# A mixture of experts: items of 32 slots on four column tiles of TensorE, weights loaded expert by expert

**Profile.** One profiled execution on the slowest core, in us unless ns is written; L12 is line 12 of the kernel. 1 busy time (PEld: TensorE's weight loads), 2 busy tenths in 40 slices (PEclk: granted clock), 3 DMA queues, 4 the chain that ended last, 5 costly groups with the idle time before them and its releaser, 6 DMA issues. The chain is left out here.

```text
span 2724.4 us, 33615 instructions
## 1 busy us (share of the span) xinstructions
PE 2519.5 (92%) x12943; PEld 1538.4 (56%) x12944; DVE 1060.0 (39%) x2210; ACT 369.6 (14%) x743; POOL 43.4 (2%) x64
## 2 busy tenths in 40 slices
PE   6998999999999799997999889998999999987998
PEld 2444333333333233336878758777876887855876
DVE  1233121121221121224381248746996443244433
ACT  2122111111111111111121210011002000131001
POOL 0000000000000000000000000000100000000000
PEclk8998999999999899998989999999999999998999
DMA  8603999999997799998434359754997553140443
GB/s 330 261 10 138 427 429 428 428 429 428 428 429 334 336 429 429 428 409 315 148 117 158 120 196 347 273 179 141 378 382 273 197 165 108 69 155 26 153 160 102
DMA packets 188019, 728.24 MB, mean 267 GB/s; under 512 B 9758, under 2 KB 103292, under 8 KB 159156
## 3 DMA queue, kind: packets, MB, share of 16 engines
q1 hardware_dynamic: 168324, 651.29, 61.2%
q0 software_dynamic: 19632, 76.09, 7.1%
HBM read 726.30 MB, written 1.05 MB: 267 GB/s over the span
## 5 line engine op out<-in xcount | busy, mean ns | idle before, releaser
L1496 PE MATMUL bank<-experts_raw,experts_xs 128*64 128x512 f32 x2112 | 472.7, 596 | 18.7 <-DMA experts_raw<-in_w_up 15.2
L1496 PEld LDWEIGHTS bank<-experts_raw,experts_xs 128*64 128x64 f32 x2112 | 147.0, 137 | 334.3 <-issue 289.3
L2379 PE MATMUL bank<-big,ffn_actT 128*128 128x512 f32 x704 | 309.1, 592 | 0.0
L1496 PE MATMUL bank<-experts_raw,tiled_act_s 128*64 128x512 f32 x1056 | 241.4, 602 | 52.1 <-DMA experts_raw<-in_w_down 50.8
L1795 PE MATMUL bank<-hT,ring 128*128 128x256 f32 x1024 | 224.7, 383 | 3.2 <-DMA ring<-in_w_in 2.1
L1795 PEld LDWEIGHTS bank<-hT,ring 128*128 128x128 f32 x1024 | 196.6, 192 | 32.1 <-issue 5.0
L2379 PEld LDWEIGHTS bank<-big,ffn_actT 128*128 128x128 f32 x704 | 130.5, 190 | 148.3 <-issue 148.3
L1630 DVE COPY tiled_spread<-bank 128x256 f32<-128x256 f32 x33 | 14.0, 425 | 441.2 <-PE bank L1532 441.2
L1496 PEld LDWEIGHTS bank<-experts_raw,tiled_act_s 128*64 128x64 f32 x1056 | 71.3, 138 | 200.3 <-issue 123.2
L2254 PEld LDWEIGHTS bank<-hT,big 128*128 128x128 f32 x1408 | 165.2, 193 | 18.3 <-issue 18.3
L2254 PE MATMUL bank<-hT,big 128*128 128x128 f32 x1408 | 166.3, 277 | 0.0
(11 more groups left out here) (479 smaller groups left out, 2645.1 us busy)
## 6 DMA issues: line engine op xcount, KB each, us to landing
experts_raw<-in_w_gate SPq DMA_DIRECT2D x64, 2048.0 KB, 23.7
experts_raw<-in_w_up SPq DMA_DIRECT2D x64, 2048.0 KB, 25.1
experts_raw<-in_w_down SPq DMA_DIRECT2D x64, 2048.0 KB, 25.5
big<-in_ffn_w_gu SPq DMA_DIRECT2D x88, 1024.0 KB, 9.5
ring<-in_mod_w POOLq DMA_DIRECT2D x30, 2048.0 KB, 10.8
big<-in_ffn_w_down SPq DMA_DIRECT2D x44, 1024.0 KB, 5.1
ring<-in_w_in SPq DMA_DIRECT2D x16, 2048.0 KB, 8.5
mla_wm<-in_w_mod SPq DMA_DIRECT2D x24, 1024.0 KB, 6.7
```

What stands on the lines that cost most here:

```text
L1496: last = nc.tensor.matmul(bank[b][h * HALF:(h + 1) * HALF, :], stationary(kt), raw[p][:, k, h * C:(h + 1) * C], start=kt == 0, stop=kt == ...
L2379: last = nc.tensor.matmul(bank[b][:], actT[:, s, f, t * P:(t + 1) * P], wd[:, s, f, n * 512:(n + 1) * 512], start=start and f == 0, stop=s ...
```

**Timings so far.**

| | before |
|---|---|
| time, median of 3 runs (lowest to highest) | 2725.25 us (2723.86 to 2725.43) |
| the profiled execution's own time, and its span | 2726.04 us, 2724.4 us |
| TensorE (PE) busy, share of the span | 2519.5 us, 92% |
| gate and up products (L1496), instructions and busy time | 2112, 472.7 us |
| down products (L1496), instructions and busy time | 1056, 241.4 us |
| items, by the copies into the spread tile (L1630) | 33 |
| DMA over the span | 728.24 MB, 267 GB/s |

**Task.**

```python
def moe(h, w_router, b_router, w_gate, b_gate, w_up, b_up, w_down, b_down):
    logits = jnp.dot(h, w_router) + b_router
    top_logit, top_idx = lax.top_k(logits, TOP_K)      # 4 of 32
    gates = jax.nn.softmax(top_logit, axis=-1)
...
    def expert_block(args):
        xb, e = args
        g = jnp.minimum(xb @ w_gate[e] + b_gate[e], SWIGLU_LIMIT)
        u = jnp.clip(xb @ w_up[e] + b_up[e], -SWIGLU_LIMIT, SWIGLU_LIMIT)
        act = g * jax.nn.sigmoid(SWIGLU_ALPHA * g) * (u + 1)
        return act @ w_down[e] + b_down[e]
...
    y_pairs = ys[dest] * pair_gate[:, None]
    return jnp.zeros_like(h).at[pair_tok].add(y_pairs)
```

**Modification.** Items have 32 slots, so an expert with 33 to 64 tokens has two items and one with 65 to 96 has three. In the gate and up products the four column tiles of 32 columns hold gate and up, each for two halves of the output columns, in one bank; gate and up are interleaved by blocks of 512 rows, and a block needs both buffers. The down product splits its rows by even and odd and the columns by halves over the four tiles, and the scatter, which is as before, adds the two parts. Down of the item before, and the gather of the next, stand between the two halves of gate and up. One copy and four transposes turn gate and up together. SyncE loads expert by expert: gate and up of the first row block, of the second, then down. ScalarE takes the result of down before that of gate and up.

```diff
-SLOTS = 64
+SLOTS = 32
...
+    def rows_of(self, bank):
+
+        return bank[:].rearrange("p (j c) -> p j c", j=4)[:, :, 0:2 * SLOTS]
...
+    GATE_UP, DOWN = (0, 2, 1, 3), (4, 5)
+
     def __init__(self, st):
-        self.nc, self.ins, self.parts = st.nc, st.core.ins, KT // ROWS
-        self.raw = [st.sb(f"raw{i}", [P, ROWS, D]) for i in range(3 * self.parts)]
-        self.landed = [st.sem(f"landed{i}").sem for i in range(3 * self.parts)]
-
-    def load(self, sp, which, m, free=None):
+        self.nc, self.ins = st.nc, st.core.ins
+        self.raw = [st.sb(f"raw{i}", [P, ROWS, D]) for i in range(6)]
+        self.landed = [st.sem(f"landed{i}").sem for i in range(6)]
+
+    def load(self, sp, which, p):
         which = which if not isinstance(which, int) else slice(which, which + 1)
-        for q in range(self.parts):
-            p = self.parts * m + q
-            if free is not None:
-                free(p)
-            source = self.ins[("w_gate", "w_up", "w_down")[m]][which, ROWS * q * P:ROWS * (q + 1) * P, :]
-            self.nc.sync.dma_start(self.raw[p][:], source.rearrange("o (p k) n -> p (o k) n", p=P))\
-                .then_inc(self.landed[p], 16)
+        source = self.ins[("w_gate", "w_up", "w_down")[p // 2]][which, ROWS * (p % 2) * P:ROWS * (p % 2 + 1) * P, :]
+        self.nc.sync.dma_start(self.raw[p][:], source.rearrange("o (p k) n -> p (o k) n", p=P))\
+            .then_inc(self.landed[p], 16)
...
-    PARTS, C, HALF = KT // ROWS, 512, 64
+    C, HALF = 512, 2 * SLOTS
...
-            def load(e, m):
+            def load(e, pieces):
                 last = ended(e - 1)
                 which = slice(e, e + 1) if isinstance(e, int) else bass.ds(e, 1)
-                weights.load(sp, which, m, lambda p: sp.wait_ge(used[p], last))
-
-            load(1, 0)
-            load(1, 1)
-            with sp.Fori(2, E) as e:
-                load(e, 0)
-                load(e, 1)
-                load(e - 1, 2)
-            load(E - 1, 2)
+                for p in pieces:
+                    sp.wait_ge(used[p], last)
+                    weights.load(sp, which, p)
+
+            with sp.Fori(1, E) as e:
+                load(e, weights.GATE_UP + weights.DOWN)
...
-            def product(expert, m, b, stationary):
-                for q in range(PARTS):
-                    p = PARTS * m + q
-                    pe.wait_ge(landed[p], 16 * expert + 16)
+            def gate_up(e, *halves):
+                if 0 in halves:
+                    after(pe, xs_ready, e)
+                    after(pe, gu_copied, e)
+                expert = expert_at(pe, e)
+                for q in halves:
+                    for m in range(2):
+                        pe.wait_ge(landed[2 * m + q], 16 * expert + 16)
+                    for k in range(ROWS):
+                        kt = ROWS * q + k
+                        for m in range(2):
+                            for h in range(2):
+                                o = (2 * m + h) * SLOTS
+                                last = nc.tensor.matmul(bank[G][o:o + SLOTS, :], tiles(xs)[:, kt % 4, kt // 4, :],
+                                                        raw[2 * m + q][:, k, h * C:(h + 1) * C],
+                                                        start=kt == 0, stop=kt == KT - 1)
+                            if k == ROWS - 1:
+                                last.then_inc(used[2 * m + q], 1)
+
+            def down(e):
+                after(pe, act_ready, e + 1)
+                expert = expert_at(pe, e)
+                for q in range(2):
+                    pe.wait_ge(landed[4 + q], 16 * expert + 16)
                     for k in range(ROWS):
                         kt = ROWS * q + k
                         for h in range(2):
-                            last = nc.tensor.matmul(bank[b][h * HALF:(h + 1) * HALF, :], stationary(kt),
-                                                    raw[p][:, k, h * C:(h + 1) * C], start=kt == 0, stop=kt == KT - 1)
-                    last.then_inc(used[p], 1)
-
-            def gate_up(e):
-                after(pe, xs_ready, e)
-                after(pe, g_taken, e)
-                expert = expert_at(pe, e)
-                product(expert, 0, G, lambda kt: tiles(xs)[:, kt % 4, kt // 4, :])
-                gather(e + 1)
+                            o = (2 * h + k % 2) * SLOTS
+                            last = nc.tensor.matmul(bank[Y][o:o + SLOTS, :], tiles(act_s)[:, kt % 4, kt // 4, :],
+                                                    raw[4 + q][:, k, h * C:(h + 1) * C],
+                                                    start=kt < 2, stop=kt >= KT - 2)
+                    last.then_inc(used[4 + q], 1)
+
+            def turn_gu(e):
+                after(pe, gu_copied, e + 1)
                 after(pe, u_taken, e)
-                product(expert, 1, U, lambda kt: tiles(xs)[:, kt % 4, kt // 4, :])
-
-            def down(e):
-                after(pe, act_ready, e + 1)
-                product(expert_at(pe, e), 2, Y, lambda kt: tiles(act_s)[:, kt % 4, kt // 4, :])
-
-            def turn(count, rows, copied, b, done):
-                after(pe, copied, count)
                 for j in range(4):
-                    last = nc.tensor.transpose(bank[b][:, j * P:(j + 1) * P], rows[:, adjacent(j)], core.ident[:])
-                last.then_inc(done, 1)
+                    last = nc.tensor.transpose(bank[T][:, j * P:(j + 1) * P], gu_rows[:, adjacent(j)], core.ident[:])
+                last.then_inc(gu_turned, 1)
+
+            def turn_x(e):
+                after(pe, x_copied, e)
+                for j in range(4):
+                    last = nc.tensor.transpose(bank[X][:, j * P:(j + 1) * P], x_rows[:, adjacent(j)], core.ident[:])
+                last.then_inc(x_turned, 1)
 
             def gather(e):
                 after(pe, choice_ready, e)
                 after(pe, xs_ready, e - 1)
                 for t in range(TT):
                     for n in range(2):
-                        last = nc.tensor.matmul(bank[X][n * HALF:(n + 1) * HALF, :], choice[:, t, :],
+                        last = nc.tensor.matmul(bank[X][n * SLOTS:(n + 1) * SLOTS, :], choice[:, t, :],
...
-            gate_up(0)
-            turn(1, g_rows, g_copied, G, g_turned)
-            turn(1, x_rows, x_copied, X, x_turned)
-            turn(1, u_rows, u_copied, U, u_turned)
+            gate_up(0, 0)
+            gather(1)
+            gate_up(0, 1)
+            turn_x(1)
+            turn_gu(0)
 
             pe.wait_ge(*item.bias_in.next(pe))
             for t in range(TT):
@@ -1556,13 +1581,15 @@
                     nc.tensor.matmul(bank[2 * t + h][:], gatesT[:, t * P:(t + 1) * P], bd[:, h * C:(h + 1) * C],
                                      start=True, stop=False)
             with pe.Fori(1, items) as e:
-                gate_up(e)
-                turn(e + 1, g_rows, g_copied, G, g_turned)
+
+                gate_up(e, 0)
+                down(e - 1)
+                gather(e + 1)
+                gate_up(e, 1)
                 spreading(e - 1, x_copied, e + 1)
-                down(e - 1)
+                turn_gu(e)
                 after(pe, spread_ready, e)
-                turn(e + 1, x_rows, x_copied, X, x_turned)
-                turn(e + 1, u_rows, u_copied, U, u_turned)
+                turn_x(e + 1)
                 scatter(e - 1)
...
-                run(x_rows[:], bank[X][:], ACT.Copy).then_inc(x_copied, 1)
+                run(x_rows[0:HALF, :], bank[X][0:HALF, :], ACT.Copy).then_inc(x_copied, 1)
 
             def take_x(e):
                 after(act, x_turned, e)
-                run(xs[:], bank[X][:], ACT.Copy).then_inc(xs_ready, 1)
+                run(xs[:].rearrange("p (j c) -> p j c", j=4), item.rows_of(bank[X]), ACT.Copy).then_inc(xs_ready, 1)
 
             def take_y(e):
-                after(act, used[PIECES - 1], e + 1)
+                after(act, used[5], e + 1)
                 run(ys[:], bank[Y][:], ACT.Copy).then_inc(y_copied, 1)
 
             def take_gu(e):
-                after(act, used[PARTS - 1], e + 1)
-                run(g_rows[:], bank[G][:], ACT.Copy).then_inc(g_copied, 1)
                 take_rows(e + 1)
-                after(act, used[2 * PARTS - 1], e + 1)
-                run(u_rows[:], bank[U][:], ACT.Copy).then_inc(u_copied, 1)
+                after(act, used[3], e + 1)
+                run(gu_rows[:], bank[G][:], ACT.Copy).then_inc(gu_copied, 1)
                 after(act, g_ready, e + 1)
                 run(sig[:], gate[:], ACT.Sigmoid, scale=SWISH).then_inc(sig_ready, 1)
 
             take_gu(0)
             take_x(1)
             with act.Fori(1, items) as e:
+                take_y(e - 1)
                 take_gu(e)
-                take_y(e - 1)
                 take_x(e + 1)
...
-                after(dve, g_turned, e + 1)
-                vec.tensor_tensor(tiles(gate), turned(G), wide(cur[:, 0:KT]), ALU.add).then_inc(g_taken, 1)
```

(73 more changed lines are left out.)

**Outcome.** New time over old: 1.0361, so slower.

| | before | after |
|---|---|---|
| time, median of 4 runs each (lowest to highest) | 2724.56 us (2722.70 to 2725.43) | 2822.23 us (2818.48 to 2825.77) |
| ratio, with its 95% interval | | 1.0361 (1.0344 to 1.0379) |
| profiled execution, span | 2724.4 us | 2816.8 us |
| items | 33 | 50 |

The account below looks back on a forecast made before the run. The prediction took the expert stage as bound by weight transfers at 429 GB/s. Terms of -30 + 13 x 5.5 + 22 + 18 = +81 us, less some 5, gave about +75; it named 2798 us, slower, between 2745 and 2850.

Parts of the forecast that it names:

- the sum of about +75 us: Whole kernel: -30 + 13 x 5.5 + 22 + 18 = +81 us, less some 5 us at the end.
- The 30 us that the one double expert cost before: Expert stage before the change: the only expert with a second item lost some 30 us of transfer time, entered as -30.
- The floor: Expert stage: weight transfers at 429 GB/s take 29.3 us an expert, 939 us for 32, and that stays.
- faster products gain nothing there: Experts with one item: TensorE's shorter turn, about 17 us from 26.6, gains nothing, since the transfers set the pace.
- The number of doubles: Expert stage: items of 32 slots give an estimated 13 experts (10 to 16) a second item, entered as 13 x 5.5 us.
- its own two workings: Cost of a second item: two turns of 34 us against 29.3, about 5; the buffer handover before, 3.7 us of delay.
- a double at either end: First or last expert of the stage: if it has two items, 8 us more.
- The triple expert: Expert stage: the expert with three items costs about 22 us instead of 30.
- two turns take 34 us against 29.3, so each such expert costs about 5: Experts with two items: buffers hold one expert, so refilling waits for the second item; two TensorE turns exceed the transfers.
- Slow starts: TensorE in the expert stage: more idle time may bring slower starts, delaying the release of down; estimated 10 us in all.
- -5 us for shorter products at the end: End of the sum: shorter products at the end take off some 5 us.

**Why the prediction was right in direction and size, and wrong in one mechanism.**

The measured 2822 us lie in the forecast range of 2745 to 2850, 24 above the 2798 named (the sum of about +75 us by itself gives 2800).

**The main cause.** Items of 32 slots gave 17 of 32 experts more than one item, and each of these interrupts the weight transfers, because the buffers hold the weights of one expert and a buffer is refilled only after the last item of that expert. In one such expert the transfers ran at 21 GB/s for 3.86 us, until the second item had used the first two buffers, and at 120 for the next 2 us, in place of 429. In the kernel after the 15 double experts that another one follows take 34.6 to 37.7 us each where the transfers need 29.36, 87 us in all, and the triple one 21.7. With one item for every expert (the tokens beyond 32 left out) the kernel took 2735.3 us, 87 less; with two or more for every expert 2886.0 us in one run, 64 more. That 87 appears twice is chance: with one item each, the triple and the last expert became cheaper too, and the single experts dearer. The 30 us that the one double expert cost before are what the change gave back.

**The floor, and that faster products gain nothing there: right.** The prediction held that an expert with one item stays at the pace of the transfers. Single experts took 29.4 us behind a double one, 29.36 in the kernel before. The products became cheaper by the ratio of the column tiles: 32 instructions of gate or up take 3.64 us on four tiles, 7.09 us on two before. The Trainium skill's page "TensorEngine Tiling (Array Packing)", section "Overview", gives up to 4x for a dimension of at most 32 and 2x for 64; the trace agrees with that factor of two between them (7.09 / 3.64 = 1.95).

**The number of doubles: too low.** 13 were estimated, 16 came (15 with an expert behind them). One cost 5.8 us on the mean, where the sum used 5.5 (its own two workings gave about 5 and 3.7). So doubles cost 87.1 us in place of 71.5, which is 15.6 of the 24 us between forecast and measurement. The last expert is one more double: a double at either end was put at 8 us, and its second item cost 15.8 (51.8 us from its first product to the next block, 35.9 with one item), another 7.8. The triple expert was put at 22 us and cost 21.7.

**The step that failed: "two turns take 34 us against 29.3, so each such expert costs about 5".** The size was right, the reason was not: that two turns (34 us) and the chain below (34.6 to 34.8 us for a double behind a double) come to nearly the same is luck. If two turns of TensorE set the time, 1.72 us less work in a turn would save that twice in every double, 58 us in all. With half of down left out the kernel took 2811.6 us, 11 less; with the same amount left out of gate and up, in the second block (the products with the last 512 rows of the weights), 2800.8 us, 21 less. Where the work stands decides. Down stands before a wait for the second block, and its time is hidden by it; the gather stands there too, but was not tried. A double is a chain of transfers and of what lies between two of them, here with the numbers of one whose first product starts at 394.69 us in the trace of the kernel after (in brackets the time at the end of each step):

- 9.80 us until the second block has landed (404.49);
- 7.61 us for its products, the copies, the turns and the scatter, up to the second item (412.10);
- 3.43 us for the first block (the products with the first 512 rows) of the second item, which frees its two buffers (415.53);
- 0.87 us until SyncE issues the second of the two refills (416.40), and 13.04 us until TensorE uses them (429.44), of which two pieces of 2 MB at 429 GB/s are 9.8.

The middle of this, from 404.49 to 429.44 without those 9.8 us, is 15.2 us. In that time the transfers have only down of the expert to do, 9.8 us. The difference, 5.4 us, is what a double costs, and the gap in the transfers agrees: from 412.10 to 420.00 us they move less than 429 GB/s would by 5.3 us of transfer time. The step from 404.49 to 412.10 is the one that the run with half of the second block left out shortens, and there the way from the first item to the second became 1.7 us shorter where the start was not slow (15.71 us against 17.41).

The restart in it is 3.2 us beyond the 9.8 (13.04 less 9.8). The Trainium skill's page "DMA: Bandwidth & Descriptors", section "Anatomy of one DMA", puts the fixed cost of a transfer at about 2.0 us, for transfers issued by GpSimd. On SyncE's queue this trace shows 3.2 us for two transfers, from the start of the second issue.

**Slow starts: foreseen, small here, large in reserve.** The prediction estimated 10 us for slower starts after idling; single experts show 7 us in excess. But with one item for every expert they cost 1.5 us an expert, some 45 us: TensorE waited about 12.4 us, its granted clock was 0.78 on the mean of that stretch and 0.50 in the first 4 us of one first block, and the block took about 5.8 us in place of 3.64. So even without any second item the new structure was 0.4% slower than the kernel before (1.0023 to 1.0059), although the 30 us stall of before was gone. That the late down buffers carry this from TensorE to the transfers is read from the trace (refills issued 7.67 us behind the start of the block against 5.42, and the transfers at 197 GB/s for 3 us there against 437) and was not tried by itself.

**The end.** The stage ended 98.7 us later, the span was 92.4 longer in the profiled executions: 6 us came back in the first products of the next block. At its start the stage loses 12.5 us: the kernel before did its first five experts in 14.8 us less than five turns of 29.36 us, the kernel after gains only 2.3 on its first. At its end it would gain 16.8 with one item for the last expert (35.9 us against 52.7 before). The prediction had -5 us for shorter products at the end, and nothing for the start. Why these three came so was not tried.

**What to carry to other kernels.**

When weights stream through buffers that hold just one unit, count the units that are used twice before making the items smaller: each second use stops the refill, and the price is the chain from the last landing over the second use to the next landing, less the transfer that is still under way. Shorten or move only what stands in that chain; work before a wait for a transfer is free as long as the wait remains, and taking it away only lengthens the wait. Whether more buffers or another order of the loads would hide the second use was not tried here. A faster engine behind a transfer-bound loop waits longer, and the start after the wait can be slow enough to delay the release of buffers.

**What the runs showed of the hardware that was not expected.**

The less TensorE had to do, the lower was its granted clock. With all experts double it was 1.00 from 600 to 900 us, with 16 doubles (from 500 to 1300 us) 0.90 to 0.93, with none 0.78. With half of the second block of gate and up left out, TensorE waited 2.2 to 3.1 us before the first block of an expert behind a double, about 1 us in the kernel after; in 10 of 16 cases that block then took 5.0 to 5.3 us in place of 3.64. One with 5.34 us had a granted clock of 0.61 in its first 3.4 us, one with 3.64 us had 1.00 in its first 3 us. With half of down left out the waits were 2.1 to 3.0 us, and 11 of 16 such blocks took 5.0 to 5.4 us, but the doubles did not become longer, since the block stands before the wait for the second one. In the first of these two kernels the single experts took 8.3 us more together, most of the 11 us by which it missed the 32 that the shorter chain should have given.
